# Modulation columns from TensorE with the weights standing still, and a new place for layer 1's modulation

## The chip, the cores and the metric

The kernel runs on one core of one Trainium2 chip. The metric is the device time of the whole program in microseconds; lower is better. Three timed runs of the kernel before gave a median of 3481.49 us (3469.58 to 3482.5). The profile is one more execution, which took 3457.81 us, with a span of 3456.0 us.

Engine names in this document are those of the profile: PE is TensorE (PEld its weight loads), DVE VectorE, ACT ScalarE, POOL GpSimd, SP SyncE.

## The reference

One step of a backbone of two layers. Each layer runs twice: once on a group of 128 context tokens, once on a group of 256 latent tokens (two tiles of 128). Layer 1 of a group needs layer 0 of the same group; the context group needs nothing of the latent one.

```python
def trunk_layer(x, cond, p, lambda_init, cache):
    sh1, sc1, g1, sh2, sc2, g2 = jnp.split(jax.nn.silu(cond) @ p['w_mod'] + p['b_mod'], 6, axis=-1)
    mix, ctx_tensors = token_mixing(modulate(x, sh1, sc1), p, lambda_init, cache)
    x = layer_norm_affine(DEEPNORM_ALPHA * x + g1[:, None] * mix, p['ln1_g'], p['ln1_b'])
    ffn = peer_ffn(modulate(x, sh2, sc2), p['peer_w_q'], p['peer_subkeys'], p['peer_u'], p['peer_v'])
    x = layer_norm_affine(DEEPNORM_ALPHA * x + g2[:, None] * ffn, p['ln2_g'], p['ln2_b'])
    return x, ctx_tensors
```

- The modulation is the first line. `w_mod` is 1024 x 6144 for each layer; `cond` is one vector for the context group and one for the latent group. The product depends on no token, so it may be made at any time. Both groups of a layer use the same `w_mod`, with different vectors: the kernel makes both columns at once.
- `token_mixing` projects the modulated tokens to 3232 columns, runs four mixers (a gated product and three attentions), weighs their outputs with 4 x 1024 gates (a product of the same modulated tokens with a 1024 x 4096 matrix) and multiplies by `w_out`.
- `peer_ffn` makes queries, compares them with 2 x 128 keys for each of 8 heads, chooses 16 of 16384 experts for each head and token (a top-16 of sums of two top-16s), gathers for each of the 128 choices of a token one row of `peer_u` and one of `peer_v` (1024 floats each), takes the gelu of each dot product with `peer_u`'s row times a gate, and sums the rows of `peer_v` with these weights.

Everything is float32.

## The kernel before, in words

**Stages and work items.** `STAGES` lists four stages m: 0 is layer 0's context tile, 1 layer 0's two latent tiles, 2 layer 1's context tile, 3 layer 1's latent tiles. `stage_items` lists the work items of a stage in order: `mod` and its relatives (the modulation), `hT` (normalised tokens turned and modulated), `proj` (projection, seven parts j of 512 columns, the last one 160 wide), `norms`, `gate`, `sgu`, `tt`, `mq` to `mkt`, then the attention heads (`s`, `pt`, `o`) with gates and branches between them, `outs`, `mix` (the product with `w_out`), `ln1`, `h2T`, `h2`, `pq` (queries), `ps` (key scores) and `topk` (the choice of experts; 4 groups of 2 heads for each tile, 15 pieces each).

**The six tiles of experts.** The row work of a tile (gather, dot, gelu, weight, sum) is cut in 64 steps of two experts. `schedule` and `deal` spread the steps of the three tiles of a layer over the items of later stages, evenly by the numbers in `cost`: the context tile's steps over the latter part of its own choice and all of the latent stage's mixing, the two latent tiles' steps over the latent choice, the next context stage and its choice. Gathers are issued by POOL (L1656), dots are DVE (L1209), gelu is ACT (L978), the row sums are PE products with a diagonal matrix (L694, two products of 512 columns for each row; the diagonal is made by ACT, L988) or, for some rows, DVE (L1232).

**One order for all engines.** `program` merges items and steps to one list, and every engine runs its part of each entry in that order. An engine that waits in an item holds back all that stands behind it on this engine. PSUM has six banks for items, used in turn.

**Weights.** SP issues one transfer of 1 MB (or less) for each entry of `SLOTS`, in order (L658), each as soon as the user of the same place before has ended (`W_BEFORE`). While stage 0 runs there are eight places (3 in `wring` and 5 in `ring`, whose space the expert rows take later); behind `HEAD_LAST` there are three, in `wring`. A projection gives its first half back early (`half_used`), all others give back both halves at their end.

**The modulation.** Twelve parts j of 512 columns a layer, two slots of 1 MB each, made in two ways:

- `mod` (L733): the stationary operand is `silu`, 128 x 2, the moving one the weights, 128 x 512; eight products to an output of 2 x 512. DVE or ACT copies it (L1490), and `modt` (L745) turns it by four small transposes to 128 x 8; DVE adds the bias (L1494). Parts 0 to 3 of both layers, and 10 and 11 of layer 1.
- `macc` (L1303, L1306): DVE multiplies the weights with the two vectors and adds up, 16 instructions of 128 x 512 a part; then `modt` (L748) sums over the partitions by eight PE products, whose moving operand is one column of ones. Parts 4 to 11 of layer 0, 4 to 9 of layer 1.

Layer 0's parts 0 to 9 stand at the start of stage 0, parts 4 to 9 between its projections, 10 and 11 behind the first quarter of `pq`. Layer 1's parts have the same places in stage 2. `hT` needs parts 0 to 3, `gb` and `h2T` need 4 to 9, the end of an expert tile (`fg`) needs 10 and 11.

**Work drawn forward from stage 1.** `work` puts the latent stage's start and its projections into gaps: projection 0 behind the first gates of stage 0, 1 behind `outs`, 2 behind `ln1`, 3 behind the last `ps`, and 4 to 6 with the first gates between the pieces of stage 0's choice (groups 1 to 3 of four; 45 pieces).

## Time and profile before

| | |
|---|---|
| median of three runs | 3481.49 us |
| the profiled execution | 3457.81 us, of which span 3456.0 us |
| PE busy | 2605.9 us, 75% |
| DVE busy | 2164.1 us, 63% |
| POOL busy | 1753.6 us, 51% |
| ACT busy | 719.3 us, 21% |
| moved by the DMA engines | 1071.01 MB, mean 310 GB/s |
| of it by POOL's gathers (q0) | 805.40 MB |
| `mod`, PE L733 | 160 records |
| `macc`, DVE L1306 | 196 instructions |

How to read it. A float32 matmul stands in the trace as two records of MATMUL and two of LDWEIGHTS, so x16 is eight matmuls; the listing of the order counts matmuls. A timeline row has the start and the length in us, the engine, the line, the operation with its output and inputs, the number of records, and in brackets the idle time before it and what ended it. A row of a stretch has its bounds and its length, then for each engine the busy time with the number of instructions (PE, PEld, DVE, ACT, POOL), then the clock that PE was granted as a share of 2.4 GHz (0.50 is 1.2 GHz), the busy share of the DMA engines and GB/s. The first stretch, 0 to 376 us, is stage 0 up to its choice of experts; no expert row moves in it. 376 to 541.5 us is the choice of stage 0 with the late latent projections; 541.5 to 976 us the rest of the latent stage; 976 to 1250 us its choice; 1250 to 1830 us stage 2 to its key scores; 1830 to 2075 us the choice of stage 2.

### The profile page before, as it was taken

To read this page: it belongs to the slowest core of one execution; us is meant where nothing else is said; L and a number is where in the kernel's file an instruction comes from. 1 tells how busy PE (TensorE), PEld (TensorE's weight loads), DVE (VectorE), ACT (ScalarE), POOL (GpSimd) and SP (SyncE) were. 2 spreads that over 40 slices of the span, in tenths; PEclk is the share of its full clock that TensorE was granted. 3 is DMA by queue.
4 is the path that set the end of the run, shared out by engine and by line. 5 is a ranking of instruction groups with operands and counts; after the bars stand their busy time and mean duration, and the time that the engine had idled before them with its cause. 6 is when DMAs were issued, how large, how long until landed. Compare 5 with 4: busy or idle time off the path is not lost.

```text
span 3456.0 us, 29938 instructions
## 1 busy us (share of the span) xinstructions
PE 2605.9 (75%) x8932; PEld 1486.6 (43%) x8932; DVE 2164.1 (63%) x5368; ACT 719.3 (21%) x1825; POOL 1753.6 (51%) x1540
## 2 busy tenths in 40 slices
PE   7897967989766677668886759798978667767666
PEld 2585535656542223245643224465746222222222
DVE  4524587664678975654448953666665879646555
ACT  1121113441111110023111111254211112111111
POOL 0000275444447764434347863554434677767775
PEclk9898988999978788788998779999989888988878
DMA  7655598877769999877889987887877899999998
GB/s 310 262 201 219 203 340 299 295 268 297 285 242 357 341 354 355 326 276 303 342 338 381 337 311 272 310 306 276 324 268 267 301 377 342 380 339 363 366 356 305
DMA packets 262815, 1071.01 MB, mean 310 GB/s; under 512 B 29824, under 2 KB 30592, under 8 KB 233728
## 3 DMA queue, kind: packets, MB, share of 16 engines
q0 software_dynamic: 221184, 805.40, 63.1%
q1 hardware_dynamic: 38304, 253.14, 19.1%
q10 hardware_dynamic: 3168, 10.55, 0.8%
q8 instruction: 74, 1.21, 0.1%
q14 instruction: 85, 0.70, 0.1%
HBM read 1065.67 MB, written 3.31 MB: 309 GB/s over the span
## 4 chain that ended last, share of the span: by engine, by line
PE 41%; DVE 22%; POOL 15%; issue 12%; DMA 9%; another core or an unknown queue 1%; ACT 1%; SPq 0%; DVEq 0%; ACTq 0%; POOLq 0%
PE psum L783 9%; POOL ring L1656 9%; PE psum L694 8%; PE psum L771 6%; POOL work L1656 6%; DMA wring<-in_wpack 5%; PE psum L942 5%; DVE ring L1209 3%; DVE work L1306 3%; PE psum L921 2%; PE psum L733 2%; PE psum L805 2%; DVE work L1209 2%; DMA ring<-in_peer_v,experts 2%; DMA ring<-in_peer_u,experts 1%
## 5 line engine op out<-in xcount | busy, mean ns | idle before, releaser
L694 PE MATMUL psum<-ring,wdiag 128*128 128x512 f32 x1772 | 987.0, 697 | 426.1 <-ACT wdiag L988 198.5
L1656 POOL DMA_INDIRECT ring<-in_peer_u,experts x488 | 578.3, 1185 | 992.6 <-DVE dots L1209 447.3
L1656 POOL DMA_INDIRECT ring<-in_peer_v,experts x620 | 690.1, 1113 | 502.5 <-PE psum L694 323.4
L694 PEld LDWEIGHTS psum<-ring,wdiag 128*128 128x128 f32 x1772 | 365.0, 219 | 952.1 <-issue 681.4
L1209 DVE CUSTOM_DVE_ANT_0 work<-work 128x1024 f32<-128x1024 f32 x280 | 336.9, 1223 | 129.3 <-DMA work<-in_peer_u,experts 108.4
L1656 POOL DMA_INDIRECT work<-in_peer_u,experts x280 | 313.9, 1121 | 110.8 <-issue 85.0
L783 PE MATMUL psum<-work,wring 128*128 128x256 f32 (+1 forms) x1760 | 339.1, 352 | 36.6 <-DMA wring<-in_wpack 30.4
L1209 DVE CUSTOM_DVE_ANT_0 ring<-ring,work 128x1024 f32<-128x1024 f32 x232 | 279.5, 1222 | 110.1 <-DMA ring<-in_peer_u,experts 93.3
L1209 DVE CUSTOM_DVE_ANT_0 ring<-ring,h2a 128x1024 f32<-128x1024 f32 x256 | 304.7, 1221 | 62.8 <-DMA ring<-in_peer_u,experts 62.5
L783 PEld LDWEIGHTS psum<-work,wring 128*128 128x128 f32 x1760 | 297.7, 204 | 90.1 <-issue 60.9
L978 ACT ACTIVATE acts<-dots 128x2 f32<-128x2 f32 x384 | 77.7, 203 | 1146.7 <-DVE dots L1209 842.3
L694 PE MATMUL psum<-work,wdiag 128*128 128x512 f32 x444 | 239.4, 679 | 73.0 <-DMA work<-in_peer_v,experts 35.6
L771 PE MATMUL psum<-wring,work 128*128 128x512 f32 (+1 forms) x544 | 229.9, 581 | 79.9 <-DMA wring<-in_wpack 74.4
L1232 DVE SCALAR_TENSOR_TENSOR acc<-ring,wts,acc 128x1024 f32<-128x1024 f32 x171 | 219.1, 1281 | 22.3 <-issue 16.5
L1656 POOL DMA_INDIRECT work<-in_peer_v,experts x148 | 171.1, 1156 | 74.5 <-issue 60.3
L988 ACT ACTIVATE wdiag<-consts,wts 128x128 f32<-128x128 f32 x554 | 198.6, 388 | 13.7 <-PE psum L694 7.7
L771 PEld LDWEIGHTS psum<-wring,work 128*128 128x128 f32 x544 | 105.1, 204 | 199.7 <-issue 122.7
L694 PEld LDWEIGHTS psum<-work,wdiag 128*128 128x128 f32 x444 | 93.7, 221 | 219.5 <-issue 149.2
L1617 DVE SCALAR_TENSOR_TENSOR work<-work,psum 128x256 f32<-128x256 f32 (+1 forms) x128 | 45.0, 352 | 197.7 <-PE psum L805 161.8
L942 PE MATMUL psum<-work,wring 128*128 128x256 f32 (+1 forms) x800 | 145.2, 342 | 0.2 <-DMA wring<-in_wpack 0.2
L942 PEld LDWEIGHTS psum<-work,wring 128*128 128x128 f32 x800 | 130.0, 191 | 17.5 <-issue 4.3
L1081 ACT ACTIVATE work<-psum,cols 128x256 f32<-128x256 f32 (+1 forms) x128 | 53.4, 420 | 319.9 <-PE psum L783 298.6
(200 smaller groups left out, 2892.6 us busy)
## 6 DMA issues: line engine op xcount, KB each, us to landing
wring<-in_wpack SPq DMA_DIRECT2D x175, 1024.0 KB
ring<-in_wpack SPq DMA_DIRECT2D x45, 1024.0 KB, 7.0
wring<-in_wpack SPq DMA_DIRECT2D x20, 512.0 KB
ring<-in_peer_v,experts POOLq DMA_INDIRECT x620
ring<-in_peer_u,experts POOLq DMA_INDIRECT x488
work<-in_peer_u,experts POOLq DMA_INDIRECT x280
work<-in_rows ACTq DMA_DIRECT2D x4, 1024.0 KB
wring<-in_wpack SPq DMA_DIRECT2D x3, 896.0 KB
```

The costliest lines, as they stand in the source:

```text
L694: last = nc.tensor.matmul(psum[:, 6 + q, :], wdiag[:, SUM_NO[e] % SMALL, :], row(V_SLOT[e])[:, 512 * q:512 * (q + 1)], start=(e % KSEL == ...
L733: last = nc.tensor.matmul(out[0:2, :], silu[:, k, :], w[k // 4][:, k % 4, :], start=(k == 0), stop=(k == KD - 1))
L771: last = nc.tensor.matmul(outb[i][:, 0:width], v.hT[:, kk, i * P:(i + 1) * P], w[:, k, 0:width], start=(kk == 0), stop=(kk == KD - 1))
L783: last = nc.tensor.matmul(out[:, 0:N], w[k // 4][:, k % 4, n % 4 * P:(n % 4 + 1) * P], v.hT[:, k, :], start=(k == 0), stop=(k == KD - 1))
L805: last = nc.tensor.matmul(out[:, 0:N], w[:, k, n % 4 * P:(n % 4 + 1) * P], v.outT[b][:, k, :], start=(k == 0), stop=(k == BRANCH_K[b] - 1))
L942: last = nc.tensor.matmul(outb[n][:, 0:N], w[:, k, n * P:(n + 1) * P], v.hT[:, kk, :], start=(kk == 0), stop=(kk == KD - 1))
L978: nc.scalar.activation(acts[:, s:s + PAIR], dots[:, s:s + PAIR], ACT.Gelu).then_inc(gelu_ready, 1)
L988: nc.scalar.activation(wdiag[:, d % SMALL, :], ident, ACT.Identity, scale=wts[:, e % SMALL:e % SMALL + 1])\
L1209: nc.vector.tensor_tensor_reduce(u, u, h2_of(t), 1.0, 0.0, ALU.mult, ALU.add, dots[:, e % SMALL:e % SMALL + 1]).then_inc(dots_ready, 1)
L1232: ins = nc.vector.scalar_tensor_tensor(out=acc[:, :], in0=v_row, scalar=w, in1=acc[:, :], op0=ALU.mult, op1=ALU.add)
L1306: ins = nc.vector.scalar_tensor_tensor(out=v.modacc[:, c, :], in0=w[:, k, :], scalar=s_, in1=v.modacc[:, c, :], op0=ALU.mult, op1=ALU.add)
L1656: pool.indirect_dma_start(row(slot), None, a[table], index).then_inc(got[slot], 16)
```

## The change

**What it does.** All 24 parts of the modulation are made in one way by PE (`mod`, L706 of the changed kernel): the stationary operand is a 128 x 128 block of the weights and the moving one is `silu`, 128 x 2, so the output is already turned, 128 x 2. A part has four blocks of columns times eight of rows, that is 32 products with 32 weight loads. `modt`, `macc` and the copies are gone, with the accumulator in SBUF; the bias is added by DVE, or by ACT for layer 1's parts.

**Where the parts stand.** Layer 0's parts 0 to 3 at the start, 4 to 9 behind projections 0 to 5 of stage 0 (as before), 10 and 11 now in stage 1 behind the first tile's `ln1`. Layer 1's part 0 stands behind `outs` of stage 0, parts 1 to 5 behind its `ln1`, parts 6 to 11 at the head of the pieces of its choice; all latent projections follow them there. Stage 2 has no modulation. `cost` has 5 for a `mod`. `HEAD_LAST` is now the slot of stage 0's keys: parts 6 to 11 of layer 1 use the three places of `wring`.

```diff
+def mod(l, j):
+
+    return ("mod", (0 if l or j < 10 else 1), j, l)
...
-    if m in CONTEXT:
-        out += mod_items(l, range(4))
+    if m == 0:
+        out += [mod(0, j) for j in range(4)]
...
-        if m in CONTEXT:
-
-            out += ([modt(l, 3 + j)] if j else []) + ([("macc", m, 4 + j, k, l) for k in range(2)] if j < 6 else [])
+        if m == 0 and j < 6:
+            out.append(mod(0, 4 + j))
...
-        out += [("ln1", m, i)] + [("h2T", m, i, q) for q in range(2)]
+        out += [("ln1", m, i)] + ([mod(0, 10), mod(0, 11)] if (m, i) == (1, 0) else []) + [("h2T", m, i, q) for q in range(2)]
...
-    early = begin + [x for j in range(7) for x in proj(j)] + gates_first(1)
-    behind = {("proj", 0, 1, 0): begin, gates_first(0)[-1]: proj(0), ("outs", 0): proj(1), ("ln1", 0, 0): proj(2),
-              ("ps", 0, 0, 3): proj(3)}
+    turns = [[mod(1, j)] for j in range(12)]
+    rest = [x for j in range(7) for x in proj(j)] + gates_first(1)
+    behind = {("proj", 0, 1, 0): begin, ("outs", 0): turns[0], ("ln1", 0, 0): sum(turns[1:6], [])}
...
-    rest = proj(4) + proj(5) + proj(6) + gates_first(1)
+    early = begin + rest
+    rest = sum(turns[6:], []) + rest
     step = -(-len(late) // len(rest))
...
-    return {"mod": 7, "modt": 1, "macc": 6, "hT": 1, "proj": 7, ...
+    return {"mod": 5, "hT": 1, "proj": 7, ...
...
-HEAD_LAST = max(n for n, s in enumerate(SLOTS) if s[1] == 0)
+HEAD_LAST = SLOT_OF["sub", 0]
...
                     if kind == "mod":
                         out = room(it)
                         w = [slot(("mod", m, it[3], it[2], k), 4) for k in range(2)]
-                        for k in range(KD):
-                            last = nc.tensor.matmul(out[0:2, :], silu[:, k, :], w[k // 4][:, k % 4, :], start=(k == 0), stop=(k == KD - 1))
-                        last.then_inc(psum_full, 1)
...
                         for n in range(4):
+                            for k in range(KD):
+                                last = nc.tensor.matmul(out[:, 2 * n:2 * n + 2], w[k // 4][:, k % 4, n * P:(n + 1) * P], silu[:, k, :],
+                                                        start=(k == 0), stop=(k == KD - 1))
                         last.then_inc(psum_full, 1)
```

**The order on PE in the rounds of projection and modulation, stage 0.** Before: one projection part (L771), the sum over partitions of the part that DVE made meanwhile (L748, eight products of one column).

```order
L756 MATMUL psum<-consts,work 128x128 x16
L748 MATMUL psum<-consts,work 128x1 x8
L771 MATMUL psum<-wring,work 128x512 x8
L748 MATMUL psum<-consts,work 128x1 x8
L771 MATMUL psum<-ring,work 128x512 x8
L748 MATMUL psum<-consts,work 128x1 x8
L771 MATMUL psum<-wring,work 128x512 x8
```

Now: a projection part (L729), then the 32 products of a modulation part (L706), whose weights lie in two places; the first row is the end of parts 0 to 3.

```order
L706 MATMUL psum<-silu,ring 128x2 x68
L714 MATMUL psum<-consts,work 128x128 x8
L729 MATMUL psum<-wring,work 128x512 x8
L706 MATMUL psum<-silu,wring 128x2 x4
L706 MATMUL psum<-silu,ring 128x2 x4
L706 MATMUL psum<-silu,wring 128x2 x4
L706 MATMUL psum<-silu,ring 128x2 x4
L706 MATMUL psum<-silu,wring 128x2 x4
```

The sum of eight narrow products became 32 with a weight load each, in the same place.

**The order on PE around `ln1` of stage 0.** Before: the last `mix` products (L921), the latent projection 2 (L771), the turned tokens (L756, L930), a quarter of the queries (L942), the sums of parts 10 and 11 (L748), the other queries, the keys (L954).

```order
L921 MATMUL psum<-wring,work 128x512 x12
L771 MATMUL psum<-ring,work 128x512 x16
L756 MATMUL psum<-consts,work 128x128 x8
L930 MATMUL psum<-consts,work 128x128 x8
L942 MATMUL psum<-work,ring 128x128 x32
L748 MATMUL psum<-consts,work 128x1 x16
L942 MATMUL psum<-work,ring 128x128 x80
L942 MATMUL psum<-work,wring 128x128 x16
L954 MATMUL psum<-wring,work 128x128 x16
```

Now: five parts of layer 1's modulation (160 products) stand ahead of the turned tokens (L714, L888), and the queries (L900) are in one piece.

```order
L706 MATMUL psum<-silu,wring 128x2 x32
L706 MATMUL psum<-silu,ring 128x2 x68
L706 MATMUL psum<-silu,wring 128x2 x4
L706 MATMUL psum<-silu,ring 128x2 x4
L706 MATMUL psum<-silu,wring 128x2 x4
L706 MATMUL psum<-silu,ring 128x2 x4
L706 MATMUL psum<-silu,wring 128x2 x4
L706 MATMUL psum<-silu,ring 128x2 x4
L706 MATMUL psum<-silu,wring 128x2 x36
L714 MATMUL psum<-consts,work 128x128 x8
L888 MATMUL psum<-consts,work 128x128 x8
L900 MATMUL psum<-work,ring 128x128 x80
```

Projection 2 left this place, and so did the sums of parts 10 and 11.

**The order on PE and on ACT in the choice of stage 0.** Before, PE has the keys (L954), latent projections 3 to 5 (L771), and then the first row sums (L694):

```order
L954 MATMUL psum<-wring,work 128x128 x16
L771 MATMUL psum<-wring,work 128x512 x48
L694 MATMUL psum<-ring,wdiag 128x512 x12
L771 MATMUL psum<-wring,work 128x160 x16
L694 MATMUL psum<-ring,wdiag 128x512 x12
```

Now parts 6 to 11 (192 products) and the first part of the latent projection stand ahead of the first row sums (L666):

```order
L912 MATMUL psum<-ring,work 128x128 x16
L706 MATMUL psum<-silu,wring 128x2 x192
L729 MATMUL psum<-wring,work 128x512 x16
L666 MATMUL psum<-ring,wdiag 128x512 x8
L729 MATMUL psum<-wring,work 128x512 x16
L666 MATMUL psum<-ring,wdiag 128x512 x10
```

On ACT, before, between the first group's exp (L1152) and the second's stand two projection parts (L1054 is their copy) and the first gelus (L978) and diagonals (L988):

```order
L1152 ACTIVATE gates<-gates 128x32
L1054 ACTIVATE work<-psum 128x512 x2
L978 ACT_TABLE_LOAD
L978 ACTIVATE acts<-dots 128x2
L1054 ACTIVATE work<-psum 128x512
L978 ACTIVATE acts<-dots 128x2 x2
L988 ACTIVATE wdiag<-consts,wts 128x128 x2
L1152 ACT_TABLE_LOAD
L1152 ACTIVATE gates<-gates 128x32
```

Now the bias additions of parts 6 to 9 (L1001, four a part) stand ahead of the first gelu (L936), and those of parts 10 and 11 ahead of the second, of the third and of the second group's exp (L1105):

```order
L1105 ACTIVATE gates<-gates 128x32
L1001 ACTIVATE modT<-psum,cols 128x2 x16
L936 ACT_TABLE_LOAD
L936 ACTIVATE acts<-dots 128x2
L1001 ACTIVATE modT<-psum,cols 128x2 x4
L936 ACTIVATE acts<-dots 128x2
L1001 ACTIVATE modT<-psum,cols 128x2 x4
L936 ACTIVATE acts<-dots 128x2
L946 ACTIVATE wdiag<-consts,wts 128x128 x2
L1105 ACT_TABLE_LOAD
L1105 ACTIVATE gates<-gates 128x32
```

By the same lists the row sums on PE ahead of stage 1's `sgu` were 42 products before and are 50 to 52 now; from the start of stage 2's mixing to its first gates they were 66 (248 to 314) and are 30 (266 to 296); from there to the last key scores 94 (314 to 408) and 100 (296 to 396).

## Rows read from the trace of the kernel before

**Rows 1.** The page: section 4, the chain's shares by engine.

```profile
PE 41%; DVE 22%; POOL 15%; issue 12%; DMA 9%; another core or an unknown queue 1%; ACT 1%; SPq 0%; DVEq 0%; ACTq 0%; POOLq 0%
```

**Rows 2.** Stretches of the whole program, every engine.

```profile
0.00:376.00 376.00, 303.67 (x1579) 214.46 (x1579) 154.78 (x398) 58.75 (x152) 0.20 (x4) 0.90 0.60 231
376.00:541.50 165.50, 115.84 (x276) 56.46 (x277) 142.97 (x429) 30.05 (x69) 93.32 (x77) 0.82 0.85 315
541.50:976.00 434.50, 382.26 (x1597) 276.19 (x1596) 262.96 (x581) 142.14 (x302) 206.57 (x177) 0.94 0.80 295
976.00:1250.00 274.00, 164.03 (x295) 65.49 (x294) 253.45 (x780) 51.87 (x128) 190.36 (x163) 0.75 0.86 313
1250.00:1502.00 252.00, 164.00 (x430) 69.93 (x429) 149.28 (x285) 26.03 (x77) 107.47 (x91) 0.82 0.89 333
1502.00:1830.00 328.00, 272.50 (x1426) 190.80 (x1425) 143.22 (x359) 81.92 (x225) 137.41 (x129) 0.90 0.84 325
1830.00:2075.00 245.00, 153.89 (x305) 62.99 (x303) 201.17 (x529) 42.71 (x124) 181.42 (x152) 0.79 0.92 337
```

**Rows 3.** Timeline of PE at the start: start, length, line, records.

```profile
14.15 12.58 PE L733 MATMUL psum<-wring,silu 128*2 128x512 f32 x24 [14.15 <-DMA wring<-in_wpack]
...
48.48 7.13 PE L771 MATMUL psum<-wring,work 128*128 128x512 f32 x16 [1.46 <-DVE work L1288]
```

**Rows 4.** Timeline of PE, 94 to 160: one-column products and what follows them.

```profile
94.22 1.92 PE L748 MATMUL psum<-consts,work 128*128 128x1 f32 x16 [1.96 <-DVEq L1311]
...
109.49 9.36 PE L771 MATMUL psum<-ring,work 128*128 128x512 f32 x16
...
132.51 3.54 PE L748 MATMUL psum<-consts,work 128*128 128x1 f32 x16 [8.20 <-DVEq L1311]
...
135.91 2.05 PE L783 MATMUL psum<-work,wring 128*128 128x128 f32 x8
...
159.46 1.00 PE L823 MATMUL psum<-work,ring 128*128 128x64 f32 x8
```

**Rows 5.** Stretches of PE alone: length, busy, granted clock, DMA share, GB/s.

```profile
93.00:97.00 4.00, 2.79 (x19) 1.00 0.50 158
97.00:100.30 3.30, 3.30 (x5) 0.50 0.98 405
...
109.50:114.00 4.50, 4.50 (x7) 0.50 0.99 400
...
132.50:135.90 3.40, 3.39 (x16) 0.50 0.72 236
135.90:141.30 5.40, 5.40 (x26) 0.50 1.01 378
```

**Rows 6.** Timeline of PE, 244 to 344: outs, ln1 and the queries.

```profile
244.75 7.03 PE L771 MATMUL psum<-wring,work 128*128 128x512 f32 x16
...
291.06 13.90 PE L771 MATMUL psum<-ring,work 128*128 128x512 f32 x32
...
326.14 3.55 PE L748 MATMUL psum<-consts,work 128*128 128x1 f32 x16 [10.60 <-DVEq L1311]
...
343.57 20.96 PE L942 MATMUL psum<-work,ring 128*128 128x128 f32 x160
```

**Rows 7.** Timeline of PE, 377 to 542: projections under the choice, then sgu.

```profile
377.61 44.45 PE L771 MATMUL psum<-wring,work 128*128 128x512 f32 x96 [5.11 <-DMA wring<-in_wpack]
...
541.53 3.51 PE L823 MATMUL psum<-work,wring 128*128 128x64 f32 x16
```

**Rows 8.** Timeline of PE, 867 to 897: both ln1 of the latent stage.

```profile
879.25 1.09 PE L756 MATMUL psum<-consts,work 128*128 128x128 f32 x4 [7.92 <-DVE work L1277]
...
895.67 1.94 PE L756 MATMUL psum<-consts,work 128*128 128x128 f32 x8 [10.46 <-DVE work L1277]
```

**Rows 9.** Timeline of PE, 1265 to 1341: modulation and projection of context layer 1.

```profile
1265.57 9.78 PE L733 MATMUL psum<-wring,silu 128*2 128x512 f32 x16 [7.93 <-DMA wring<-in_wpack]
...
1335.07 5.84 PE L771 MATMUL psum<-wring,work 128*128 128x512 f32 x8 [7.75 <-DMA wring<-in_wpack]
```

99 lines of the change are left out of this document (14 added, 85 removed).

## The prediction

> **What bounds the kernel now.** I read the page's chain first, then the program by stretches, then PE's timeline where the change is. The chain gives PE 41%, DVE 22%, POOL 15%, DMA 9% [rows 1]: no engine binds throughout, so each stage is read by itself. In the first 376 us no expert row moves, the DMA engines are 60% busy and PE is busy 304 us [rows 2]: here the chain is PE's, with waits for DVE's `macc`, and every us added is a us of the total, since the first experts are chosen at its end. In 376 to 541.5 us DVE is busy 143 of 165.5 us and PE 116: PE has 50 us of slack. In 541.5 to 976 us PE is busy 88%. From 976 to 1250 us DVE is busy 93%; from 1250 to 1502 us the DMA engines are 89% busy at 333 GB/s, with waits of 7.75 us for weights inside the projections [rows 2, 9].
>
> **What a turned part costs.** The trace has no product with 128 weight columns and two moving ones, but it has the sums of `modt`, with one moving column. Eight of them take 3.40 us (132.51 to 135.91) at the granted clock 0.50, and 1.92 us at 1.00 [rows 4, 5]: the weight load sets the time, 0.425 and 0.24 us each. A part has 32: 13.6 us at half clock, at most 7.7 and at least 6.8 (half of 13.6) at the full one. The part it replaces took 7.03 us at full clock in the other form, like eight projection products of as many columns [rows 6], so the price is decided by the clock.
>
> The clock: at 94.22 PE starts one-column products behind 1.96 us of idleness, then works without a gap, and at 97 the clock falls to 0.50 [rows 4, 5]. At 132.51 it starts them at half clock, works without a gap for 8.8 us, and the clock rises only at 141.3, 5.4 us after the products of 128 columns began (135.91); behind another eight of them it rises 4.5 us after the wide ones began (109.49 to 114) [rows 4, 5]. So narrow products, busy or not, did not hold the clock and did not raise it. A product of two columns is nearer to one column than to 128. I take it that turned parts run at half clock, but for about 4 us of carry behind wide products (97 less the end of the last wide ones, 94.22 - 1.96 = 92.3). A part directly behind wide work: 4 us for 18 products, 14 more at 0.425, so 10 us. Wide work behind a part runs its first 4.4 us at half speed: a projection part took 9.36 us there, not 7.1 [rows 3, 4].
>
> The Trainium skill (TensorE: Matmul & The Clock Gate, section "Why this matters for your kernels") advises to keep TensorE busy without gaps to get and hold the full clock. By that rule back-to-back turned parts would run at 2.4 GHz; these rows speak against it, and it is the first rival below.
>
> **Stage 0 to its key scores.**
> - Parts 0 to 3 start at 14.15 as before and take 4 x 13.6 = 54 us, to 69. With the turned tokens the first projection starts at 72.5, not 48.48 [rows 3]: +24.
> - Six rounds of projection and part: 9.3 + 10 = 19.3 us, 116 together, with the last narrow projection (4.3) and the latent tokens (2.8) 123: gates at 195.5, not 135.91. They take 9.8 us as before. Behind them latent projection 0 (13.9 us) is gone; `norms` ends inside the gates, so `sgu` starts at 205, not 159.46 [rows 4]. Total by here: +45.5.
> - Behind `outs` a part (10, and 2 for slow gates) stands for projection 1 (2 x 7): -2.
> - Behind `ln1` five parts, 10 + 4 x 13.6 = 64.4, and 3 for the slow start of the next, stand for 13.9 and 1.5 of idleness: +52. DVE's `ln1` covered projection 2 entirely; it covers only the first of the parts.
> - Parts 10 and 11 leave the queries: between 315.5 and 343.57 PE did only their sums, behind waits of 10.6 and 10.5 us for DVE [rows 6]: -28, and -3 for the slow clock behind them. DVE's products for eight parts go too, but nothing else waited for them.
> Sum: +64, key scores done at 437 instead of 377.61 - 5.11 = 372.5 [rows 7] (bounds +50 and +78: carry of the clock 2.5 to 5 us at eight places). Weights don't bind: 2 MB a part, and the slots of eight are refilled in a few us.
>
> **The choice of stage 0, to `sgu` of stage 1.** Added on PE: six parts at 13.6 = 82; latent projections 0 to 2, 3 x 13.9 = 42 [rows 6]; eight more row sums, 7. The parts have three places of `wring` and give them back only at their end, so the second MB of each is asked for when the part before has ended: a wait like the 5.11 us before projection 3 [rows 7], six times, 31 (with row traffic 7.75 each [rows 9], 47). Sum 162. PE's busy 116 [rows 2] less 10 for sums that no longer run slow, plus 162, plus 5 of waits that stay, is 273, for a stretch of 165.5: +107. DVE cannot fill the time, for on ACT the gelus stand behind the parts. Four of the tile's 64 steps are done earlier than before; that spares the rest of the stage 8 MB, 27 us at 295 GB/s, but of PE, which is 88% busy there [rows 2], only 7 us: -13 between the two. Net +94. Lower bound: the rows, not PE, decide, and all old idleness is filled, +40; upper: 7.75 us waits and no idleness filled, +120.
>
> **`ln1` of stage 1.** Parts 10 and 11 of layer 0 stand between it and `h2T`. PE is free at 879.25 - 7.92 = 871.3; the first part waits some 3 us more for its second MB, asked for when `mix` ends, the second part 6 for its own: 871.3 + 3 + 13.6 + 6 + 13.6 = 907.5, where `h2T` started at 879.25 [rows 8]: +28, I take +29 with the slow clock behind it (bounds +12 and +32).
>
> **What comes back.** Stage 2 loses its parts: 24 MB of weights, six parts of PE at 7 us, six of DVE. In 1250 to 1502 us PE did the parts, then projections with waits of about 7.75 us for weights [rows 9]. This stretch moved 252 x 0.333 = 84 MB; 20 MB of parts and 12 steps of 2 MB leave it; 40 MB at the same rate are 120 us: -132. The 12 steps come back: by the order six in the choice before, +12 MB, +36 (DVE is at 93% there); two in 1502 to 1830, paid by the 4 MB of parts 10 and 11, whose products and waits were 30 us of that chain, half of it hidden, -15; four in the choice behind, +8 MB, +24. Sum -87; the bytes alone, 24 MB at 333 GB/s, give -72; all waits for weights gone, -130. I take -95, a little above the sum, for DVE is freed too.
>
> **Sum.** +64 + 94 + 29 - 95 = +92. The profiled execution of 3457.8 us would become 3550. Its time lies 23.7 us below the median of the three runs, 3481.5; the same addition to the median is 3573, and I say 3570. From layer 1's latent stage on (2075 us) nothing moves.
>
> **Rivals.**
> 1. *Full clock: faster.* Two moving columns are activity enough, or being busy is, so all 24 parts run at 7.1 us. Then the start gains 1, `sgu` comes at 145, -15; `outs` -7; `ln1` +20; queries -28: -30. The choice adds 44 + 42 + 7 + 31 less 50 of slack and 13: +61. `ln1` of stage 1 +17, stage 2 -105 with less disturbance. Sum -57: 3425. It is the one mechanism for the other side; the sign turns where a part costs about 9.7 us on average. For it: nothing measured has two columns. Against: the fall and both late rises in the rows. 9%. (The Trainium skill's rule of the sentence above is for it.)
> 2. *The rows hide it.* The choice is bound by gathers and DVE (143 of 165.5 us), so parts and projections slip into PE's and DMA's holes: +35 instead of +94; and stage 2 gives 115: +64 + 35 + 29 - 115 = +13, 3495. For it: 15% of DMA time is free. Against: the gelus stand behind the parts in ACT's order, the row sums on PE too. 14%, split between no change and both sides.
> 3. *More waiting.* Each wring wait 7.75 to 12 us and half the stage 2 gain: +64 + 120 + 32 - 72 = +144, 3625. 13%.
> That the change doesn't do what it says (the parts go) is excluded by the order.
>
> **How the numbers follow.** Forecast 64% at 3570, its own range 3525 to 3615. Widened to the others, 3455 to 3635 takes in rival 2 and most of rival 3, and leaves out rival 1 (about 1 in 10) and 1 in 20 at the top. A measurement of this kernel tells about 0.5%, 17 us, from no change. Faster 0.12 (rival 1 and a part of 2), the same 0.10, slower 0.78.
>
> **What would show it.** In the changed profile: the granted clock near 0.5 from 14 to 70 us and in each stretch of L706; a part 13.6 us, 7.1 if rival 1 holds; the first projection at 72, `sgu` of stage 0 near 205, key scores done near 437; waits for `wring` before the parts of the choice; `sgu` of stage 1 near 710; stage 2 from its start to its gates 120 us instead of 252. The forecast is wrong if the clock is 1.0 in those stretches, or if `sgu` of stage 1 comes before 650.

## The result, and the profile after

The changed kernel took 3557.74 us (median of 10 runs, 3544.7 to 3573.84), the kernel before 3470.66 us in the same comparison (10 runs, 3461.28 to 3482.5). The ratio is 1.0249, 95% interval 1.0225 to 1.0273: slower by 2.5%. The forecast was 3570 us, +92 us on the profiled execution. The medians of this comparison differ by 87.1 us, and the two profiled spans by 90.8 us (3456.0 to 3546.8 us). The forecast had started from a median of 3481.49 us, 11 us above the one measured here.

The page of the changed kernel, section 4, the chain that ended last, by engine and by line:

```profile
PE 45%; POOL 16%; DVE 15%; issue 12%; DMA 8%; another core or an unknown queue 3%; ACT 1%; ACTq 0%; SPq 0%; DVEq 0%; POOLq 0%
POOL ring L1579 10%; PE psum L666 9%; PE psum L706 8%; PE psum L741 8%; PE psum L729 7%; POOL work L1579 6%; PE psum L900 5%; DMA wring<-in_wpack 5%; DVE ring L1162 3%; PE psum L763 2%; PE psum L879 2%; DVE work L1162 2%; DMA ring<-in_peer_u,experts 1%; DMA ring<-in_peer_v,experts 1%
```

The chain gave PE 41% and DVE 22% before [rows 1]. Now L706, the turned modulation products, is 8% of the chain by itself. A share says that the products lie on the path, not what they cost there; for that the program has to be read by stretches.

The timeline of PE in the changed kernel, from its start to `sgu` of stage 0 (start, length, line, names, shape, records, two for a matmul; idle before and what ended it):

```profile
13.76 15.49 PE L706 MATMUL psum<-silu,wring 128*128 128x2 f32 x72 [13.76 <-DMA wring<-in_wpack]
...
39.35 29.15 PE L706 MATMUL psum<-silu,ring 128*128 128x2 f32 x136
68.36 1.95 PE L714 MATMUL psum<-consts,work 128*128 128x128 f32 x8
71.77 9.12 PE L729 MATMUL psum<-wring,work 128*128 128x512 f32 x16 [1.46 <-DVE work L1241]
...
134.93 9.95 PE L729 MATMUL psum<-ring,work 128*128 128x512 f32 x16
144.72 11.13 PE L706 MATMUL psum<-silu,ring 128*128 128x2 f32 x64
...
209.00 1.00 PE L781 MATMUL psum<-work,ring 128*128 128x64 f32 x8
```

The four parts at the start take 54.6 us without a gap, 13.7 each, and the first projection begins at 71.77, not at 48.48 [rows 3]. A part between projections takes 8.8 to 11.4 us (five of the six 10.8 to 11.4) and costs the projection behind it 1.7 to 3 us (9.95 for what takes 7.1 at full clock). `sgu` starts at 209.0, where it was 159.46 [rows 4].

The same view in the choice of stage 0, where it was one wait of 5.11 us and three projections [rows 7]:

```profile
449.25 11.95 PE L706 MATMUL psum<-silu,wring 128*128 128x2 f32 x64 [0.53 <-DMA wring<-in_wpack]
466.27 13.78 PE L706 MATMUL psum<-silu,wring 128*128 128x2 f32 x64 [5.07 <-DMA wring<-in_wpack]
487.03 13.78 PE L706 MATMUL psum<-silu,wring 128*128 128x2 f32 x64 [6.98 <-DMA wring<-in_wpack]
...
543.31 13.78 PE L706 MATMUL psum<-silu,wring 128*128 128x2 f32 x64 [5.02 <-DMA wring<-in_wpack]
...
728.51 1.94 PE L781 MATMUL psum<-work,wring 128*128 128x64 f32 x8 [6.59 <-DVEq L1293]
```

And the chain of waits there, piece by piece (start, length, what):

```profile
466.27 13.80 PE psum L706 x64
480.09 6.81 DMA wring<-in_wpack
487.03 13.80 PE psum L706 x64
500.85 4.81 DMA wring<-in_wpack
```

Part, weight transfer, part, weight transfer: of the second MB of a part nothing overlaps with a product, since it finds its place only when the part before has ended. What waited on other engines meanwhile (448 to 560 us; engine and line, what it waited for: us in total, times, longest):

```profile
ACT modT L1001 <- PE psum L706: 91.4, 6, 20.0
DVE wts L1173 <- ACT acts L936: 64.9, 3, 38.6
POOL ring L1579 <- DVE dots L1162: 53.8, 5, 36.0
```

ACT waits for the parts, the gelus stand behind them on ACT, DVE waits for the gelus and POOL's gathers for DVE: row work stands largely still behind the narrow products (POOL is busy 22.65 of the 105 us from 449 to 554, in the rows below). No run has the bias additions elsewhere in ACT's order, so what this order alone costs stays open.

Stretches of the changed kernel (from:to, length, busy time and instructions of PE, PEld, DVE, ACT and POOL, granted clock, DMA share, GB/s):

```profile
0.00:452.00 452.00, 419.27 (x2321) 373.15 (x2321) 71.15 (x262) 58.48 (x169) 0.20 (x4) 0.80 0.53 202
449.00:554.00 105.00, 77.78 (x371) 77.52 (x371) 41.95 (x153) 6.16 (x25) 22.65 (x21) 0.51 0.57 213
...
728.00:1185.00 457.00, 407.07 (x1705) 300.68 (x1706) 253.85 (x567) 130.02 (x286) 184.39 (x159) 0.91 0.72 268
1185.00:1501.00 316.00, 180.30 (x338) 70.27 (x336) 283.52 (x839) 57.30 (x149) 229.55 (x189) 0.79 0.88 316
1501.00:1595.00 94.00, 86.50 (x254) 43.73 (x254) 39.81 (x86) 18.26 (x48) 54.22 (x51) 0.92 1.01 410
1595.00:1888.00 293.00, 240.79 (x1321) 175.16 (x1320) 146.03 (x361) 81.53 (x216) 136.90 (x126) 0.92 0.91 355
```

Against [rows 2]: the clock up to the key scores fell from 0.90 to 0.80 and DMA from 60% to 53% (the parts at the start count as 1.00 in it, which the last section shows to be too high). In the choice's parts the clock is 0.51, the lower of its two levels, and DMA 57%. Stage 2 from its start to `sgu` is 94 us with DMA at 1.01 by this view, where it was 262.9 us, most of them in the row of 1250 to 1502 us with DMA at 0.89. The stretch behind it is 22 us shorter, with DMA at 0.91 instead of 0.84.

The account by stage, each length from landmarks of the two timelines (end of the key scores, start of `sgu`, start of `h2T`, first sum of the second tile):

| stretch | before | after | difference | forecast |
|---|---|---|---|---|
| start to end of stage 0's key scores | 372.5 | 448.7 | +76.2 | +64 |
| choice of stage 0, to `sgu` of stage 1 | 169.0 | 279.8 | +110.8 | +107 |
| rest of stage 1, to its key scores | 434.5 | 457.0 | +22.5 | +29 - 13 |
| choice of stage 1, to the start of stage 2 | 274.6 | 315.5 | +40.9 | +36 |
| stage 2 to `sgu` | 262.9 | 93.9 | -169.0 | -132 |
| `sgu` to the key scores of stage 2 | 314.9 | 292.9 | -22.0 | -15 |
| choice of stage 2 | 222.7 | 245.3 | +22.6 | +24 |
| all that follows | 1404.8 | 1413.7 | +8.9 | 0 |

The column of differences adds up to +90.9 (the lengths are rounded; the spans differ by 90.8).

### The profile page after: what moved, and what is told of

It is laid out like the page before. It is cut to its first block, busy times and chain, and to the rows that moved or that the text cites. A ratio compares the mean times of both kernels' runs of the same rounds, so it can differ in the third digit from the quotient of the medians.

```text
span 3546.8 us, 31919 instructions
## 1 busy us (share of the span) xinstructions
PE 2777.9 (78%) x10044; PEld 1733.7 (49%) x10044; DVE 2019.6 (57%) x5126; ACT 713.2 (20%) x1854; POOL 1734.2 (49%) x1540
## 4 chain that ended last, share of the span: by engine, by line
PE 45%; POOL 16%; DVE 15%; issue 12%; DMA 8%; another core or an unknown queue 3%; ACT 1%; ACTq 0%; SPq 0%; DVEq 0%; POOLq 0%
POOL ring L1579 10%; PE psum L666 9%; PE psum L706 8%; PE psum L741 8%; PE psum L729 7%; POOL work L1579 6%; PE psum L900 5%; DMA wring<-in_wpack 5%; DVE ring L1162 3%; PE psum L763 2%; PE psum L879 2%; DVE work L1162 2%; DMA ring<-in_peer_u,experts 1%; DMA ring<-in_peer_v,experts 1%
## 5 line engine op out<-in xcount | busy, mean ns | idle before, releaser
L666 PE MATMUL psum<-ring,wdiag 128*128 128x512 f32 x1772 | 964.2, 685 | 413.5 <-DMA ring<-in_peer_v,experts 192.1
L666 PEld LDWEIGHTS psum<-ring,wdiag 128*128 128x128 f32 x1772 | 361.4, 216 | 932.4 <-issue 618.9
L741 PEld LDWEIGHTS psum<-work,wring 128*128 128x128 f32 x1760 | 294.3, 202 | 84.8 <-issue 56.0
L666 PE MATMUL psum<-work,wdiag 128*128 128x512 f32 x444 | 243.5, 687 | 86.1 <-DMA work<-in_peer_v,experts 35.2
L936 ACT ACTIVATE acts<-dots 128x2 f32<-128x2 f32 x384 | 77.9, 203 | 1086.2 <-DVE dots L1162 793.5
L729 PE MATMUL psum<-wring,work 128*128 128x512 f32 (+1 forms) x624 | 258.5, 574 | 4.4 <-DVE work L1241 2.9
L706 PE MATMUL psum<-silu,wring 128*128 128x2 f32 x864 | 173.9, 336 | 47.7 <-DMA wring<-in_wpack 47.7
L666 PEld LDWEIGHTS psum<-work,wdiag 128*128 128x128 f32 x444 | 92.4, 221 | 236.5 <-issue 152.8
L706 PEld LDWEIGHTS psum<-silu,wring 128*128 128x128 f32 x864 | 173.3, 310 | 50.9 <-issue 50.9
L729 PEld LDWEIGHTS psum<-wring,work 128*128 128x128 f32 x624 | 119.8, 201 | 137.8 <-issue 133.4
L900 PE MATMUL psum<-work,wring 128*128 128x256 f32 (+1 forms) x864 | 156.1, 343 | 4.8 <-DMA wring<-in_wpack 4.5
```

Of the source, the lines that this page charges most:

```text
L666: last = nc.tensor.matmul(psum[:, 6 + q, :], wdiag[:, SUM_NO[e] % SMALL, :], row(V_SLOT[e])[:, 512 * q:512 * (q + 1)], start=(e % KSEL == ...
L706: last = nc.tensor.matmul(out[:, 2 * n:2 * n + 2], w[k // 4][:, k % 4, n * P:(n + 1) * P], silu[:, k, :], start=(k == 0), stop=(k == KD - 1))
L729: last = nc.tensor.matmul(outb[i][:, 0:width], v.hT[:, kk, i * P:(i + 1) * P], w[:, k, 0:width], start=(kk == 0), stop=(kk == KD - 1))
L741: last = nc.tensor.matmul(out[:, 0:N], w[k // 4][:, k % 4, n % 4 * P:(n % 4 + 1) * P], v.hT[:, k, :], start=(k == 0), stop=(k == KD - 1))
L900: last = nc.tensor.matmul(outb[n][:, 0:N], w[:, k, n * P:(n + 1) * P], v.hT[:, kk, :], start=(kk == 0), stop=(kk == KD - 1))
L936: nc.scalar.activation(acts[:, s:s + PAIR], dots[:, s:s + PAIR], ACT.Gelu).then_inc(gelu_ready, 1)
```

## The experiments

All runs of an experiment are compared with the kernel before, run on the same chip: 3453.3 us for e1 to e4, 3457.14 for e5 and e6, 3453.95 for e7 and e8. The changed kernel itself was not run again beside them; its 1.0249 is from the comparison above. The theory: two moving columns take PE's clock down to its lower level, the form of the products and this clock make the loss, and the new places gain or lose little. Rivals: the new places lose, or the weight load of the new form costs by itself, at any clock.

**e1_cols128: the same products with 128 moving columns.** The two vectors are repeated 64 times in the moving operand; the weights, the number of products and the places stay, and only the first two columns of each block are read.

```diff
-    last = nc.tensor.matmul(out[:, 2 * n:2 * n + 2], w[k // 4][:, k % 4, n * P:(n + 1) * P], silu[:, k, :],
+    last = nc.tensor.matmul(out[:, 128 * n:128 * n + 128].rearrange("p (r c) -> p r c", c=2), w[k // 4][...],
+                            spread(silu[:, k, :].unsqueeze(1), 1, 64),
```

> The changed kernel with one edit: the moving operand of each modulation product is the two vectors repeated 64 times (128 columns instead of 2); the first two columns of each block are read. The number of products, their weight loads, places and transfers stay. Theory (narrow products let the granted clock fall, and a part is set by the weight load at that clock): a part takes 7.1 to 7.3 us instead of 13.6, the clock is 1.00 through the parts, stage 0's key scores end near 350 us instead of 448.7, the six parts of the choice take 7.2 us each plus the same waits of 5 us for wring, and the whole is about 3410 us in the profile, ratio to the kernel before 0.98 to 0.99. Rival A (the weight load of a modulation block is slow in itself, whatever the clock: its blocks are rows of 128 out of a 512-wide slot): the parts stay at 13.6 us and the ratio at 1.025. Rival B (more columns cost array time that the narrow form saved): parts longer than 13.6 us, ratio over 1.03. Rival C (the gain of stage 0 is real but the choice is bound by the expert rows anyway): ratio 0.995 to 1.00.

Measured: 3412.34 us, ratio 0.9855 (0.9813 to 0.9896), span 3409.3. The loss of 2.49% becomes a gain of 1.45% by making each product 64 times as wide. The timeline of PE, e1_cols128:

```profile
13.78 11.18 PE L706 MATMUL psum<-silu,wring 128*128 128x128 f32 x72 [13.78 <-DMA wring<-in_wpack]
...
104.86 7.31 PE L706 MATMUL psum<-silu,ring 128*128 128x128 f32 x64
...
361.04 9.01 PE L706 MATMUL psum<-silu,wring 128*128 128x128 f32 x64 [4.97 <-DMA wring<-in_wpack]
379.40 10.10 PE L706 MATMUL psum<-silu,wring 128*128 128x128 f32 x64 [9.35 <-DMA wring<-in_wpack]
```

A part takes 7.31 us where it took 8.8 to 13.8; only at the very start and behind the waits of the choice is it longer. The key scores end at 347.9, 100.8 us sooner than in the changed kernel. The same weight loads are in both, so it is the clock that costs and not the form. The ratio is inside the expected 0.98 to 0.99, and all three rivals fall. One loss of the new places stays: the choice still takes 258.8 us against 169.0, behind waits of 5 to 9 us (35.4 us together, 27.5 in the changed kernel), which the wider products do not shorten.

**e2_cols64: 64 moving columns.** As above with 32 copies.

```diff
+    last = nc.tensor.matmul(out[:, 64 * n:64 * n + 64].rearrange("p (r c) -> p r c", c=2), w[k // 4][...],
+                            spread(silu[:, k, :].unsqueeze(1), 1, 32),
```

> As the run before, with 32 repeats, 64 columns. In the kernel before, eight products of 64 columns (sgu of the latent stage) ran at the half clock for their 3.5 us without raising it. Theory: what holds the clock is the share of time in which columns stream. At 64 columns half of the weight load's time is covered, so it may hold a full clock but hardly raise a low one: parts at the start stay at 13.6 us, parts behind wide work 7.1; ratio between the two forms, 1.00 to 1.02. If it is instead a matter of being busy or of the number of columns in a product being over a few: like 128 columns, ratio 0.98 to 0.99. Rival A (weight blocks slow in themselves): 1.025.

Measured: 3469.53 us, ratio 1.0036 (1.0014 to 1.0058). The timeline of PE, e2_cols64:

```profile
39.25 29.22 PE L706 MATMUL psum<-silu,ring 128*128 128x64 f32 x136
...
156.41 7.25 PE L706 MATMUL psum<-silu,ring 128*128 128x64 f32 x64
...
304.63 15.35 PE L706 MATMUL psum<-silu,ring 128*128 128x64 f32 x136
...
382.69 13.89 PE L706 MATMUL psum<-silu,wring 128*128 128x64 f32 x64 [5.05 <-DMA wring<-in_wpack]
```

The clock of two stretches of these products, e2_cols64 (from:to, length, PE busy, granted clock, DMA share, GB/s):

```profile
297.50:333.40 35.90, 35.90 (x323) 1.00 0.78 294
383.00:396.00 13.00, 13.00 (x63) 0.50 0.52 181
```

The same 68 products (x136) of the same kernel take 29.22 us at the start, in a stream before which PE had done nothing, and 15.35 us in the mixing, in a stream that follows the 512-column products of `mix`. Here these products kept the clock that they found: at the lower level they stayed there for 54.8 us, at the upper one they kept it for 35.8 us (five parts). Behind the waits of 5 to 9 us in the choice they stood on the lower level (13.9 us a part); the 128-column parts of e1 are slow behind such waits too, but come back within the part (9.0 to 10.1 us). The ratio lies in the range that the first theory gave, 1.00 to 1.02, and outside that of the second. Why products of this width keep the clock and do not raise it is not shown.

**e3_oldplace: the narrow parts in the old places.** Layer 1's modulation goes back to the rounds of stage 2, parts 10 and 11 back into the queries, the latent projections back to where they were.

```diff
-    turns = [[mod(1, j)] for j in range(12)]
-    behind = {("proj", 0, 1, 0): begin, ("outs", 0): turns[0], ("ln1", 0, 0): sum(turns[1:6], [])}
+    behind = {("proj", 0, 1, 0): begin, gates_first(0)[-1]: proj(0), ("outs", 0): proj(1), ("ln1", 0, 0): proj(2),
+              ("ps", 0, 0, 3): proj(3)}
```

> The turned form alone: 2 columns as in the changed kernel, but the parts and the latent projections stand where the kernel before had them (layer 1's parts in stage 2, 10 and 11 behind the first quarter of the queries, projections 0 to 3 in the gaps of stage 0). Theory: stage 0 pays the half clock (+24 at the start, +48 in the rounds, nothing gained at latent projection 0), key scores end near 440; the choice is as before; stage 2's parts run at 13.6 us with waits for wring but give back DVE's products, so about even: ratio 1.015 to 1.025. The form, not the place, is the loss. Rival (the place is the loss: six parts in the choice and projections moved there): ratio under 1.01.

**e4_oldplace128: both edits**, 128 columns in the old places.

> The old places with 128 columns. Theory: parts at 7.1 us everywhere; key scores of stage 0 near 360, stage 2 shorter by its freed DVE waits, 10 to 30 us: ratio 0.985 to 0.995. Against the first run this tells what the new place is worth at a full clock: by the theory some 15 to 25 us in its favour (24 MB of weights leave the DMA-bound stage 2, the choice of stage 0 pays waits for wring). Rival (the new place costs by itself, the choice of stage 0 being the bottleneck): this run is faster than the first.

Measured: e3_oldplace 3557.95 us, ratio 1.0274 (1.0233 to 1.0315); e4_oldplace128 3431.61 us, ratio 0.9916 (0.9884 to 0.9948). So of four cells (2 or 128 columns, new or old places) the columns are worth 3.6 to 3.9%, the places 0.6% with 128 columns (the two intervals just overlap, though every execution of e1 is faster than every one of e4), and with 2 columns no more than the intervals leave (1.0249 against 1.0274). e3 lies just above its expected 1.015 to 1.025 and e4 inside its range; both rivals, by which the place is the loss, fall. The stretches show why the places weigh so little. e4_oldplace128, the start and the choice:

```profile
0.00:354.00 354.00, 324.00 (x2109) 264.64 (x2110) 67.69 (x246) 57.62 (x150) 0.20 (x4) 0.97 0.64 243
357.00:526.00 169.00, 115.04 (x286) 56.72 (x284) 146.44 (x447) 30.41 (x70) 95.15 (x77) 0.82 0.84 315
```

With no parts in it the choice takes 167 to 169 us (e3, e4 and the kernel before); with them 259 (e1) to 280 (the changed kernel). Stage 2 to `sgu` takes 228 us in e4 and 261 in e3, instead of 94 in the changed kernel. What the move takes from stage 2 it pays in the choices of stages 0 to 2 and in the rest of stage 1. The profiled execution of e4 took 3453.82 us, 22 us above the median of e4, so its stretches are on the long side.

**e6_narrow_choice: where the clock is lost.** As e1_cols128, but the six parts in the choice have 2 columns again.

```diff
+    few = bool(it[3]) and it[2] >= 6
+    dst = out[:, 128 * n:128 * n + (2 if few else 128)]
```

> As e1_cols128 (128 columns, new places), but the six parts of layer 1 that stand in the choice of stage 0 multiply 2 columns again; all other parts keep 128. THEORY (narrow products lower the granted clock, and what TensorE does in the choice is on its path): these six parts take 13.6 to 13.8 us each instead of 7.4 to 10.1, the granted clock of the stretch falls, and the choice goes from e1's 258.8 us back to about 280 (279.8 in the changed kernel); everything else is as in e1; ratio to the kernel before 0.989 to 0.993. RIVAL (the choice is set by the rows and the vector work, so the six parts' length doesn't matter there): choice at 255 to 262 us, ratio 0.985. The run also says how the loss of the changed kernel divides: what is not given back here (2.49% slower against 1.45% faster) is lost by the narrow parts of stage 0 and of layer 0.

Measured: 3434.4 us, ratio 0.994 (0.9918 to 0.9962), a little above the expected 0.993, and the choice at 279.0 us, as in the changed kernel (279.8). The timeline of PE, e6_narrow_choice:

```profile
384.07 13.78 PE L708 MATMUL psum<-silu,wring 128*128 128x2 f32 x64 [7.80 <-DMA wring<-in_wpack]
```

Six parts are 26 us of PE longer than in e1, and 20 of these are on the path; by the ratios this is 0.9% of the 3.9%. The other 3% are the rest: of the 119 us between the span of e6 and that of the changed kernel, 103 lie ahead of the key scores of stage 0 (345.3 against 448.7), where no rows move and nearly every us of PE is one of the total. The rival (the rows set the choice) falls.

**e5_halves: the weight waits of the choice.** As e1_cols128, but a part uses its first MB for all four blocks of outputs before it touches the second, and its place is given back at half time.

```diff
-    w = [slot(("mod", m, it[3], it[2], k), 4) for k in range(2)]
-    for n in range(4):
-        for k in range(KD):
+    for half in range(2):
+        w = slot(("mod", m, it[3], it[2], half), 4)
+        for n in range(4):
+            for k in range(4):
...
+        if half == 0:
+            last.then_inc(mod_half, 1)
```

> 128-column parts in the new places, as in e1_cols128, with one more edit: a part multiplies its first half of the weights (128 products' worth of contraction, k 0 to 3) for all four blocks of outputs before it touches the second half, and the buffer of the first half is given back as soon as that half is used, so its next transfer starts some 3.6 us (half of a 7.3 us part) earlier. In e1 the choice of stage 0 (end of its key scores to the gates' first product of stage 1) took 258.8 us, with a wait of about 5 us on a weight transfer ahead of each of its parts and parts of 9.0 to 10.1 us behind these waits. THEORY (these waits are on the path of the choice): the six waits go from about 5 to 0 to 2 us each, the parts behind them go to 7.3 to 8.5 us, and the choice is 20 to 35 us shorter, 225 to 240 us; ratio to the kernel before 0.975 to 0.981. RIVAL (the choice is bound by the row gathers, the dot products or the exponentials, and TensorE's waits lie beside them): the waits may shrink, the choice stays at 255 to 262 us, and the ratio is that of e1_cols128, 0.985.

Measured: 3358.8 us, ratio 0.9719 (0.9695 to 0.9743), the fastest version of this study. The timeline of PE in its choice:

```profile
343.31 28.75 PE L710 MATMUL psum<-silu,wring 128*128 128x128 f32 x256
374.38 12.48 PE L710 MATMUL psum<-silu,wring 128*128 128x128 f32 x96 [2.33 <-DMA wring<-in_wpack]
388.35 3.84 PE L710 MATMUL psum<-silu,wring 128*128 128x128 f32 x32 [1.49 <-DMA wring<-in_wpack]
```

The choice as a stretch, e5_halves:

```profile
343.00:560.00 217.00, 194.16 (x777) 118.41 (x775) 157.50 (x464) 38.16 (x106) 106.96 (x94) 0.94 0.95 368
```

The same stretch of e1_cols128:

```profile
347.90:606.70 258.80, 202.13 (x774) 126.43 (x773) 157.09 (x464) 37.74 (x105) 106.10 (x94) 0.90 0.82 308
```

Waits of 35.4 us in e1 are 3.8 us here, the six parts take 45 us instead of 54, the clock of the stretch is 0.94 instead of 0.90, and DMA is at 95% instead of 82%. The choice takes 216.8 us, 42 less than in e1. That is more than the 20 to 35 expected, and the ratio is below the expected 0.975: the waits had cost their own 32 us and, in the parts behind them, 9 us of lower clock. The rest of stage 1 gained 9 us more, stage 2 with the choice ahead of it 9 and the start 4; what follows the key scores of stage 2, where nothing was changed, took 15 us longer.

**e7_halves_2cols: narrow products without waits.** As e5_halves with 2 columns.

```diff
-    last = nc.tensor.matmul(out[:, 128 * n:128 * n + 128].rearrange("p (r c) -> p r c", c=2), w[:, k, ...],
+    last = nc.tensor.matmul(out[:, 128 * n:128 * n + 2], w[:, k, n * P:(n + 1) * P],
```

> e5_halves (new places, first half of each part's weights used and given back first), but with the 2 moving columns of the changed kernel in all parts. In e5 four parts stood in one stretch of TensorE without a gap in the choice (28.8 us, 7.2 each). THEORY (the clock follows how wide the products are, not whether TensorE waits between them): the parts take 13.6 us each wherever two or more stand together, also without waits between them; the choice of stage 0 is e5's 217 us and six times 6.4 us longer, less what the early buffers still save: 245 to 262 us (279.8 in the changed kernel); the ratio to the kernel before is 1.010 to 1.018. RIVAL (the waits on weights were what took the clock down, so a stream without them holds it): the parts in the choice take about 7 us, the choice is 215 to 230 us, ratio 0.985 to 1.000.

Measured: 3504.11 us, ratio 1.0147 (1.0114 to 1.018). The timeline of PE in its choice:

```profile
453.44 79.48 PE L710 MATMUL psum<-silu,wring 128*128 128x2 f32 x384
```

The stretch of these products, e7_halves_2cols:

```profile
453.50:533.00 79.50, 79.50 (x386) 79.50 (x386) 42.11 (x153) 6.48 (x26) 23.69 (x21) 0.52 0.76 290
```

All six parts stand in one row: PE is busy for 79.50 of 79.50 us, at a granted clock of 0.52. No gap took it down and no gapless work brought it up. The choice is 251 us, 29 less than in the changed kernel: the waits are gone, and the clock is not back. Ratio and choice are as the theory had them (1.010 to 1.018, 245 to 262 us), and the rival falls. With e1 and e5, which differ from the changed kernel and from e7 in the moving columns alone, this shows that the width of the products and not the waits held the clock down.

**e8_oldplace_halves: early halves in the old places.** Both edits, of e5_halves and e3_oldplace.

```diff
-    turns = [[mod(1, j)] for j in range(12)]
...
+            if half == 0:
+                last.then_inc(mod_half, 1)
```

> e5_halves with the parts of layer 1's modulation back in their old places (with the rounds of stage 2): 128 columns, halves given back early, and no part of layer 1 in the choice of stage 0. e4_oldplace128 without the halves was at 0.9916. THEORY (the early half pays where parts follow one another and their weights are the late thing, as in the choice of stage 0 in the new places; in the old places a round hides the transfer): within 10 us of e4's span of 3452, choice of stage 0 165 to 170 us, ratio 0.986 to 0.992. The new places are then worth 1.4 to 2% once the weights come early, against 0.6% before. RIVAL (the halves pay anywhere, and the places hardly matter): ratio 0.976 to 0.981.

Measured: 3394.26 us, ratio 0.9823 (0.9798 to 0.9849). Neither theory nor rival: the choice of stage 0 is 169.0 us as expected, but the halves pay elsewhere, 48 us of the profiled spans (3452.0 to 3404.3) and 37 us of the medians (3431.61 to 3394.26); the profiled execution of e4 was a long one. The stretch of stage 2 from its start to `sgu`, first e4_oldplace128:

```profile
1250.00:1477.00 227.00, 179.31 (x924) 126.07 (x923) 65.99 (x148) 22.13 (x65) 83.24 (x79) 0.90 0.87 338
```

and e8_oldplace_halves:

```profile
1245.00:1438.00 193.00, 175.02 (x924) 123.91 (x923) 66.25 (x148) 22.23 (x66) 85.00 (x79) 0.95 1.00 398
```

The waits of PE for weights in these two stretches (what waited, for what: us in total, times, longest), first e4_oldplace128:

```profile
PE psum L707 <- DMA wring<-in_wpack: 33.9, 7, 21.3
```

and e8_oldplace_halves:

```profile
PE psum L737 <- DMA wring<-in_wpack: 2.0, 3, 1.0
```

The stretch is 34 us shorter and DMA went to 100%. My expectation took it that a round of part and projection hides the transfer. In the rounds that was nearly so (waits of 0.3 to 3 us in e4), but at the start of the stage four parts stand one behind another, and the wait of 21.3 us is ahead of the second. With early weights the new places are worth 1.0% (0.9719 against 0.9823), more than the 0.6% without, less than the 1.4 to 2% expected.

## Why the prediction was right

**The price of a part, and the clock.** The rows of one-column products [rows 4, 5] were taken as the nearer neighbour of two columns: 13.6 us a part. It measured 13.7 at the start and 13.78 in five of the six parts of the choice (the first, behind wide products, 11.95). Behind wide work I took 10 us; it was 8.8 to 11.4. The weight load sets the time at either clock: 64 and 128 columns take 7.25 and 7.31 us a part at the upper one (between the bounds of 6.8 and 7.7), 2 and 64 columns 13.78 and 13.89 us at the lower. e1, e2 and e7 show that the clock, not the form, is the loss. The Trainium skill (TensorE: Matmul & The Clock Gate, section "Why this matters for your kernels") advises to keep TensorE busy without gaps; by that advice alone e7's 79.5 us of unbroken work would have run at 2.4 GHz. It ran at 1.2 but for its first microseconds (mean clock 0.52).

The reading of the clock was right on thinner evidence than it sounds. The fall at 97 us in the kernel before comes one microsecond into the next projection, and the one-column products ahead of it had lasted 1.9 us behind 1.96 us of idleness [rows 4]. The row that follows them there, kernel before:

```profile
95.99 8.81 PE L771 MATMUL psum<-wring,work 128*128 128x512 f32 x16
```

So that trace could not tell the narrow products from the idleness as what took the clock down; e7, with no idleness, does.

**Start to the key scores, +64 forecast, +76 measured.** The first projection at 72.5: 71.77. Gates at 195.5 and `sgu` at 205: 201.6 and 209.0. The first undersized term, +4 by `sgu`, is the round of projection and part, 19.3 us: a round such as 134.93 to 155.70 took 20.8, because the carry of the full clock behind wide work was shorter, and the slow start of the projections longer, than the 4 and 4.4 us assumed (the gates gave 2.4 us of it back). Another 4.2 us lie between `sgu` and `outs`, 82.6 us for 78.4, where the forecast had nothing: projection 0 no longer stands between gates and `sgu`, and PE waits 2.35 us for ACT (at 212.69, L1034, the tanh of the gates) and runs its next products at the lower clock. From `outs` to the queries it is +52.2 for +50 (the five parts 64.3 us for 64.4), and queries with keys -29.7 for -31.

**The choice, +107 forecast, +110.8 measured**, part by part: six parts of 80.9 us together for 82, six waits of 27.5 us for 31, and DVE behind ACT's gelus. This was the step on which rival 2 hung, and e6 and e5 confirm the reading: 26 us more of PE are 20 us more of the choice, and 32 us less of waiting 42 us less.

**`ln1` of stage 1.** Counted from the end of `mix`, the first turned tile came 26.9 us later than before (forecast 28), but the tile that the queries waited for only 21.3 later. DVE of the changed kernel there (start, length, line, names, idle before):

```profile
1074.60 0.16 DVE L1419 TENSOR_TENSOR modT<-psum,cols 128x8 f32<-128x8 f32 x1
1092.79 0.17 DVE L1419 TENSOR_TENSOR modT<-psum,cols 128x8 f32<-128x8 f32 x1 [18.02 <-PE psum L706]
```

DVE stood 18.02 us behind part 11 with the second tile's `ln1` queued behind it, so the old wait for DVE came after the parts (7.87 us ahead of `h2T` at 1106.90) instead of passing beside them. The 13 us that four steps done earlier were to spare the rest of the stage were not spared: what is left, +22.5 less +21.3, is +1.2. From `sgu` to the end of `mix`, the kernel before and then the changed one:

```profile
541.53:871.00 329.47, 296.80 (x1208) 207.67 (x1206) 204.42 (x474) 122.96 (x251) 157.81 (x136) 0.94 0.80 292
728.50:1061.00 332.50, 298.75 (x1195) 208.69 (x1195) 196.14 (x457) 111.83 (x239) 139.07 (x120) 0.93 0.72 266
```

DVE, POOL and the DMA engines have less to do, PE has not, and the length follows PE; this stretch was priced half by its transfers. The two errors, -8 and +14, leave +6.

**What comes back.** Stage 2 to `sgu` gave 169 us for 132; the choices took 40.9 and 22.6 for 36 and 24; 1502 to 1830 gave 22 for 15. The sum of these four is -127.5, and I used -95 for a worked sum of -87. The term that was mis-sized is the 40 MB at the old 333 GB/s: the stretch went to 410 GB/s. The rate of a stretch with waits in it was taken for the rate of the queue. These waits were also longer than the "about 7.75 us" of the prediction. The kernel before, 1250 to 1513 us:

```profile
PE psum L771 <- DMA wring<-in_wpack: 69.3, 7, 12.6
```

In the changed kernel PE waits for no weights in this stretch. So the forecast of +92 is right to 2 us by luck, by errors that cancel, though its mechanism held: +12 at the start, +4 in the choice, +6 in stage 1, -32 in what comes back, +9 in later stages, where nothing moved.

**Rival 1** (full clock, -57 us) is what e1 runs, with -46.7 us: start -24.6 for -30, the choice +89.8 for +61, the rest of stage 1 +16.4 for +17, what comes back -127 for -105. Its condition did not hold with two columns, while the sign that it gave for parts at that clock did: the point where it turns was put at 9.7 us a part, and e1 lies below it (9.1 on average in the choice, 7.3 to 8.3 elsewhere behind the first). **Rival 3** had its waits of 7.75 us and more ahead of no part (0.5 to 7); the one longer wait for weights, 14.05 us at 1663.50, stands in stage 2, which still gave back more than forecast.

Open: what the +9 us in the later stages are. Between e1 and e5 the latent stage of layer 1 and what follows it moved by 13 us as well, without an edit there, so they may be no more than one execution's difference from another.

## What to carry to other kernels

Before products are turned so that few columns move, read what the granted clock does beside the narrowest products that the trace already has: the price of the new form is set by it, and a lower level also slows the first microseconds of the wide work that follows (9.95 us for 7.1 here). Where narrow products are needed, repeating the moving operand is free as long as the weight load sets the time (here up to the 128 columns tried), and it brought 3.9%. A part that is moved into a choice or a wait has to bring its weights' places with it: look when the transfer of the next part may start, and give a buffer back at the half rather than at the end.

## What the runs showed of the hardware that I had not expected

- Products of 64 columns kept the clock that they found: behind wide ones they took 7.3 us a part, but at the start of the program they stayed at the lower level for 54.8 us, and behind waits of 5 to 9 us they took 13.9 us a part (e2_cols64). In the kernel before such products stand only in short runs, 4 to 8 in `sgu`, too few to tell this by.
- Moving operands of up to 128 columns cost nothing beside f32 weight loads: at the upper clock 32 products took 7.25 us with 64 columns and 7.31 us with 128 (e2, e1), at the lower one 13.78 us with two and 13.89 us with 64 (e6, e2).
- At the start of the program the clock column says 1.00 where the products say otherwise: in the changed kernel 68 products take 29.15 us from 39.35 on; the same number takes 15.35 us at full clock in e1. There the length of a known product is the better witness. Its row in the stretches:

```profile
18.00:68.00 50.00, 50.00 (x236) 50.00 (x236) 0.50 (x3) 0.00 (x0) 0.00 (x0) 1.00 0.54 216
```
